# Sample index scores in four column groups, ScalarE's page numbers read before unit 0, and the top rounds split around unit 7's low part

**Profile.** One profiled execution on the slowest core, in us unless ns is written; L12 is line 12 of the kernel. 1 busy time (PEld: TensorE's weight loads), 2 busy tenths in 40 slices (PEclk: granted clock), 3 DMA queues, 4 the chain that ended last, 5 costly groups with the idle time before them and its releaser, 6 DMA issues.

```text
span 1204.5 us, 24770 instructions
## 1 busy us (share of the span) xinstructions
PE 1161.0 (96%) x9290; PEld 1067.3 (89%) x9294; DVE 891.1 (74%) x1759; ACT 558.5 (46%) x1012; POOL 91.6 (8%) x141
## 2 busy tenths in 40 slices
PE   8999988999999999999999999899999999999995
PEld 3959844589999999999999988699999999999995
DVE  2279999857899488586777667778896795795676
ACT  2342158744654353443334566645642443543334
POOL 4424400200000000000500000000000000000000
PEclk9999989999999999999999999899999999999998
DMA  7676580143223324233433211042223233233322
GB/s 213 176 223 221 154 261 15 45 136 105 70 70 115 94 75 138 70 106 106 157 104 107 73 57 53 12 149 70 71 71 123 87 106 92 85 106 105 90 86 71
DMA packets 62704, 128.45 MB, mean 107 GB/s; under 512 B 8027, under 2 KB 36859, under 8 KB 62475
## 3 DMA queue, kind: packets, MB, share of 16 engines
q1 hardware_dynamic: 52699, 114.38, 30.2%
q0 software_dynamic: 3360, 6.56, 1.8%
q10 hardware_dynamic: 6544, 6.17, 1.6%
HBM read 122.52 MB, written 5.86 MB: 107 GB/s over the span
## 4 chain that ended last, share of the span: by engine, by line
PE 79%; DVE 14%; ACT 2%; issue 2%; DMA 1%; SPq 1%; ACTq 0%; DVEq 0%
PE PS L718 34%; PE PS L915 20%; PE PS L750 12%; PE PS L1233 3%; PE PS L1045 2%; PE PS L1001 2%; PE PS L986 2%; PE PS L1015 1%; DVE SC L2480 1%; DVE MX L2478 1%; DVE PB L2306 1%; DMA KVR<-cacheV 1%; DVE MSK L2489 1%; SPq L479 1%; PE PS L1179 1%
## 5 line engine op out<-in xcount | busy, mean ns | idle before, releaser
L718 PE MATMUL PS<-XH,WHI 128*128 128x260 f32 x1088 | 221.8, 285 | 0.7 <-DVE XL L2349 0.7
L718 PE MATMUL PS<-XH,WLO 128*128 128x260 f32 x1088 | 219.4, 283 | 0.0
L718 PE MATMUL PS<-XL,WHI 128*128 128x260 f32 x1088 | 219.1, 283 | 0.0
L718 PEld LDWEIGHTS PS<-XH,WHI 128*128 128x128 f32 x1088 | 167.6, 189 | 5.9 <-issue 4.8
L718 PEld LDWEIGHTS PS<-XH,WLO 128*128 128x128 f32 x1088 | 167.8, 189 | 0.0
L718 PEld LDWEIGHTS PS<-XL,WHI 128*128 128x128 f32 x1088 | 167.4, 188 | 0.0
L1295 ACT ACTIVATE WHI<-WRAW 128x1024 fp32r<-128x1024 f32 x72 | 76.3, 1059 | 178.4 <-PE PS L718 136.3
L1826 DVE TENSOR_TENSOR WLO<-WRAW,WHI 128x1024 fp32r<-128x1024 f32 x64 | 79.3, 1238 | 98.8 <-ACT WHI L1295 98.7
L915 PE MATMUL PS<-HH,RNH 128*128 128x260 f32 x384 | 109.2, 284 | 2.4 <-DVE RNL L1966 2.4
L915 PE MATMUL PS<-HL,RNH 128*128 128x260 f32 x384 | 108.5, 283 | 0.0
L915 PE MATMUL PS<-HH,RNL 128*128 128x260 f32 x384 | 108.5, 283 | 0.0
(11 more groups left out here) (349 smaller groups left out, 2797.7 us busy)
## 6 DMA issues: line engine op xcount, KB each, us to landing
WRAW<-wall SPq DMA_DIRECT2D x168, 512.0 KB, 3.7
BT<-bias_skewed SPq DMA_DIRECT2D x16, 256.0 KB, 5.0
X<-xT SPq DMA_DIRECT2D x4, 520.0 KB, 6.9
X<-xT SPq DMA_DIRECT2D x1, 2080.0 KB, 11.3
yT<-X SPq DMA_DIRECT2D x8, 260.0 KB
KVB<-cacheK SPq DMA_DIRECT2D x16, 128.0 KB, 3.3
KVX<-cacheK SPq DMA_DIRECT2D x16, 128.0 KB, 3.2
KVB<-cacheK POOLq DMA_DIRECT2D x16, 128.0 KB, 3.9
```

Source lines behind the costliest of these rows:

```text
L718: mm = pe.matmul(PS[:, 2 * slot + g, 0:TG], tile, x[:, k, TG * g:TG * g + TG], start=(k == 0 and w is w_hi and x is hi), stop=(k == KT - 1 ...
```

**Starting point.**

| | before |
|---|---|
| median of 3 runs | 1205.24 us |
| profiled execution | 1206.22 us, span 1204.5 us |
| TensorE matmuls busy | 1161.0 us (96%) |
| VectorE busy | 891.1 us (74%) |
| ScalarE busy | 558.5 us (46%) |
| GpSimd busy | 91.6 us (8%) |
| mean DMA rate | 107 GB/s |
| mean granted TensorE clock | 0.991 |

**Task.**

```python
q, k, v, qi, ki, wi = a_project(x, w_in, idx_g, idx_b)   # qi: 8 index heads of 64; wi: 8 weights
keys_ki = concatenate([past_ki, ki], axis=1)             # 1024 + 1 keys for each of 8 samples
s = einsum('bqhe,bse->bqhs', qi, keys_ki)
score = einsum('bqhs,bqh->bqs', relu(s), wi) * IDX_SCALE
score = where(admissible, score, NEG)
_, idx = top_k(score, topk)          # 256 of 1025 keys for a sample, 128 for a prompt query
out = softmax(q @ k[idx] + bias) @ v[idx]
```

**Change tried.** The sample index scores no longer accumulate four products into 64 rows. Each of the four key blocks gets its own 32 columns of QB and writes its own 32 PSUM rows, of which 16 hold scores (8 heads of 2 samples) and 16 are zero; SR, WD and WB grow from 64 to 128 partitions, and the constant mask for WD is laid out to match. ScalarE reads its page numbers before the loop over units, where it had read them at unit 6 ahead of the rectifications. Of the ten top rounds that VectorE ran before unit 7's low part, six stay ahead of it and four follow it.

```diff
--- before.py
+++ after.py
@@ -203,7 +203,7 @@
 
 
 
-C_ID, C_ONE, C_CAUS, C_WIN, C_WD, C_BLK, C_SAM, C_END = 0, 128, 256, 384, 640, 704, 832, 840
+C_ID, C_ONE, C_CAUS, C_WIN, C_WD, C_BLK, C_SAM, C_END = 0, 128, 256, 384, 640, 768, 896, 904
 H_SEQ, H_DEC, H_WIN, H_END = 0, 640, 640 + 1025, 640 + 1025 + 128
 
 
@@ -216,7 +216,8 @@
     dist = i + P - np.arange(2 * P)[None, :]
     c[:, C_WIN:C_WIN + 2 * P] = np.where((dist >= 0) & (dist < P), 0.0, NEG)
     for b in range(DB):
-        c[b, C_WD + 8 * b:C_WD + 8 * b + 8] = 1.0
+        at = C_WD + 32 * (b // 2) + 8 * (b % 2)
+        c[b, at:at + IDXH] = 1.0
         c[NH * b:NH * b + NH, C_SAM + b] = 1.0
         c[NH * b + 1:NH * b + NH, C_BLK + NH * b:C_BLK + NH * b + NH] = 1.0
     h = np.concatenate([one_hot(511 - np.arange(640)), one_hot(PAST - np.arange(PAST + 1)),
@@ -280,7 +281,7 @@
         HL = place("HL", [P, KT, TOK], F32R)
 
         IK = place("IK", [P, 4, 1025], at=hw)
-        SR = place("SR", [HD, 1025], at=hw + 4104)
+        SR = place("SR", [P, 1025], at=hw + 4104)
         ORD = place("ORD", [P, 1025], at=hw + 4104)
         QB = place("QB", [P, 2176], at=hw + 4104 + 1032)
         PB = place("PB", [P, 3, 1024], at=hw)
@@ -350,12 +351,12 @@
         IGB = place("IGB", [P, 2, HD])
         SNK = place("SNK", [P, NH])
         SND = place("SND", [P, 1])
-        WB = place("WB", [HD, P])
+        WB = place("WB", [P, P])
         HSF = place("HSF", [P, 16])
         TF = place("TF", [P, 4])
         CNT = place("CNT", [P, 1])
         IND = place("IND", [P, 1])
-        WD = place("WD", [DB, HD])
+        WD = place("WD", [DB, P])
         PT = place("PT", [1, 64], I32)
         EPSC = place("EPSC", [P, 1])
         TBL = place("TBL", [P, 1])
@@ -1073,9 +1074,9 @@
                 pe.wait_ge(ikn_ready, 1)
                 for c0, c1 in spans:
                     for c in range(4):
-                        mm = pe.matmul(PSF[0:HD, 2048 + c0:2048 + c1],
-                                       QB[:, HD * c:HD * c + HD], IK[:, c, c0:c1],
-                                       start=(c == 0), stop=(c == 3))
+                        r = slice(32 * c, 32 * c + 32)
+                        mm = pe.matmul(PSF[r, 2048 + c0:2048 + c1], QB[:, r], IK[:, c, c0:c1],
+                                       start=True, stop=True)
                     mm.then_inc(ds_mm, 1)
 
             def sample_sums():
@@ -1105,7 +1106,7 @@
                                  CST[0:DB, 0:DB])
                     pe.wait_ge(wd_ready, 1)
                     pe.wait_ge(seq_ev, 1)
-                    pe.transpose(PS[0:HD, 6, 0:DB], WD[:], CST[0:DB, 0:DB]).then_inc(kit_mm, 1)
+                    pe.transpose(PS[:, 6, 0:DB], WD[:], CST[0:DB, 0:DB]).then_inc(kit_mm, 1)
                 if u == 5:
                     pe.wait_ge(kit_ev, 2)
                     pe.wait_ge(wb_ev, 1)
@@ -1663,6 +1664,8 @@
                                  ).then_inc(seq_ev, 1)
             act.wait_ge(kstat, 1)
             nc.scalar.activation(KSD[:], KMV[:, :, 1], ACT.Sqrt, bias=EPSC[:]).then_inc(ksd, 1)
+            act.wait_ge(pt_in, 16)
+            numbers = page_numbers(act, 2, V_HALF + V_LATE)
             items = [(t, h) for t in range(1, QT) for h in range(IDXH)]
             for u in range(STATIC_UNITS):
                 if u == 5:
@@ -1674,10 +1677,9 @@
                                              PS[:, 4 + n % 4, 0:(t + 1) * P], ACT.Relu
                                              ).then_inc(is_relu, 1)
                 if u == 6:
-                    numbers = page_numbers(act, 2, V_HALF + V_LATE)
                     for n, (c0, c1) in enumerate(((0, 512), (512, 1024), (1024, 1025))):
                         act.wait_ge(ds_mm, n + 1)
-                        nc.scalar.activation(SR[:, c0:c1], PSF[0:HD, 2048 + c0:2048 + c1],
+                        nc.scalar.activation(SR[:, c0:c1], PSF[:, 2048 + c0:2048 + c1],
                                              ACT.Relu).then_inc(ds_relu, 1)
                     act.wait_ge(ds_sum, 1)
                     nc.scalar.activation(DS[:], PSF[:, 2048:2048 + 1025], ACT.Copy,
@@ -1704,8 +1706,8 @@
                                          ).then_inc(kit_ev, 1)
                     nc.scalar.activation(
                         WB[:].rearrange("p (b h) -> p b h", b=DB),
-                        PS[0:HD, 6, 0:DB].rearrange("p (b o) -> p b o", o=1).broadcast_to(
-                            [HD, DB, NH]), ACT.Copy).then_inc(wb_ev, 1)
+                        PS[:, 6, 0:DB].rearrange("p (b o) -> p b o", o=1).broadcast_to(
+                            [P, DB, NH]), ACT.Copy).then_inc(wb_ev, 1)
                 if u == 3:
                     act.wait_ge(kid, 1)
                     act.dma_start(io["kip"], KID[:, 0:QT, 0, :]).then_inc(outs, 16)
@@ -2383,9 +2385,9 @@
             dve.wait_ge(nat_ev, 5)
             dve.wait_ge(cst_in, 16 * 10)
             V.tensor_copy(IDR[:], ident).then_inc(idr_ready, 1)
-            V.tensor_tensor(WD[:].rearrange("p (b h) -> p b h", b=DB),
-                            NAT[0:DB, 4:5, HD:HD + IDXH].broadcast_to([DB, DB, IDXH]),
-                            CST[0:DB, C_WD:C_WD + HD].rearrange("p (b h) -> p b h", b=DB),
+            V.tensor_tensor(WD[:].rearrange("p (b h) -> p b h", h=IDXH),
+                            NAT[0:DB, 4:5, HD:HD + IDXH].broadcast_to([DB, P // IDXH, IDXH]),
+                            CST[0:DB, C_WD:C_WD + P].rearrange("p (b h) -> p b h", h=IDXH),
                             ALU.mult).then_inc(wd_ready, 1)
             for t in range(5):
                 ins = V.bn_stats(KST[:, t, :], NAT[:, t, 0:HD])
@@ -2424,7 +2426,7 @@
 
                 dve.wait_ge(z_qb, 1)
                 dve.wait_ge(ev_act, 4)
-                qv = QB[:, 0:320].rearrange("p (c x) -> p c x", x=80)
+                qv = QB[:, 0:P].rearrange("p (c x) -> p c x", x=32)
                 for half in range(2):
                     for par in range(2):
                         src = UQ[HD * par:HD * par + HD, 0:4, SEQ:TOK].rearrange(
@@ -2490,8 +2492,9 @@
                                       accum_out=CNT[:]))
                 V.tensor_scalar(IND[:], CNT[:], TOPK_S - 0.5, None, ALU.is_ge).then_inc(r_ind, 1)
 
-            prompt_rounds(10)
+            prompt_rounds(6)
             low_part(7, 1)
+            prompt_rounds(4)
             dve.wait_ge(ds_ev, 1)
             for r in range(DIGITS):
                 if r:
```

**Estimate beforehand.** VectorE's ten rounds and low part ahead of the first count set the end, so 0 of TensorE's 5.4 us arrives; plus 1.4 us clock, minus 1 to 1.5 us low parts, sum about 0: 1205.0 us, range 1200.8 to 1208.5 us.

**After the run.** New time over old: 1.002, so close to no change.

The changed kernel takes 1207.47 us (median of 11 runs, 1204.88 to 1210.72 us) against 1205.48 us for the kernel before (11 runs): ratio 1.002, 95% interval 1.0011 to 1.003. It is slower by 2.0 us, a little but clearly. Its profiled execution took 1209.11 us, span 1207.4 us, mean granted clock 0.986; it is 1.6 us above the median, so its losses are probably larger than the usual ones.

A forecast was written before the change was run, and what follows sets the result against it.

The forecast's parts named there:

- the sum of the small terms: Around units 6 and 7: plus 1.4 us for the clock, minus 1 to 1.5 us for GpSimd's low parts, about 0.
- VectorE sets the time of the first digit: Before unit 7: VectorE's indicator stays at 98.8 us, so the digit product moves only from 99.40 us to about 99.0 us.
- none of the scores' gain reaches the end: Behind unit 6: TensorE's gain becomes a wait, the mask and value loads stay put, 0 of 5.4 us arrives.
- the scores' new time: Sample scores on TensorE: from 7.50 us to about 2.1 us, as the same shape in four column groups suggests.
- the page numbers: ScalarE reading 14 page numbers in its idle time before unit 0's eviction removes what would have become the wait.
- GpSimd's low parts: Coming earlier, they may miss tiny VectorE operations they now stretch to 0.67 us from 0.16 us: minus 1 to 1.5 us.
- strongest way to be slower: Clock low over more of unit 7, following digits late, page numbers delaying unit 2's high part: 1210 us; slower 0.11.
- The wait and the clock: At unit 7: TensorE waits some 4.9 us, about 4 us at half rate follow, VectorE hides part: plus 1.4 us.
- the stretch of the kernel before that the forecast pointed to: A stretch with 0.84 us of work in 3 us, around which the clock was granted at 0.81, then 0.50.

**Why the prediction was half right: the gain was lost as foreseen, the sum of the small terms was wrong.**

**The main cause.** In the first projection TensorE works in units of 96 matmuls, and from unit 7 on a tiny product at the start and in the middle of a unit turns VectorE's indicator into one digit of the sample's top-256 search. Dividing the sample scores into four column groups made TensorE 5.5 us faster ahead of that, where it only waits for VectorE. It stood idle for 6.55 us ahead of unit 7, its granted clock fell to 0.50, the 1.2 GHz level, and unit 7's first half ran at about half speed: 5.76 us between the first two digits instead of 3.08 us. VectorE, whose chain of counts leads to the sample mask, then waited 2.74 us for digits that had always been ready (1.47 us in a second execution). With useless matmuls put into that wait the clock there stayed full and the kernel took 1205.05 us, and with the old scores put back alone it took 1205.29 us, against 1205.48 us before the change and 1207.47 us with it; the unedited changed kernel, measured once more, took 1206.97 us.

**Right: VectorE sets the time of the first digit, and none of the scores' gain reaches the end.** The forecast was that ten top rounds (VectorE's search steps for the prompt) and one low part (VectorE's half of splitting unit 7's weights) still stand ahead of the first count, whatever their order, so that the first digit moves from 99.40 us to about 99.0 us. It ran at 99.64 us, and the 0.6 us between are less than the 1.2 us by which VectorE's first count came late (below). The forecast's list of VectorE's work leaves out 1.7 us of masking between the last index score and the first round, which changes nothing, as its times were read from the trace. With four of those rounds left out, the kernel took 1202.5 us, 4.5 us less than the changed kernel on the same chip (12 runs, 1200.12 to 1211.81 us). With them only moved behind the sample mask it took 1207.24 us: the mask was 4.9 us earlier after the cast than in the kernel before, but the queries behind the moved rounds were not, and TensorE idled 5.33 us there instead.

**Right: the scores' new time.** Forecast 2.1 us from the same shape in the attention; measured 1.97 us, from 7.50 us. The Trainium skill, TensorEngine Tiling (Array Packing), section Theoretical Speedup, gives up to 4 times where the small dimension is at most 32; 3.8 times was measured here.

**Right: the page numbers.** ScalarE's reading of the numbers of the value pages, moved ahead of the first unit, was said to be free there. ScalarE spends its time from 35.96 to 42.84 us there, TensorE was busy without a gap from 34 to 64 us in both kernels, and the kernel with only the numbers and the split rounds changed took 1205.29 us.

**Wrong: the sum of the small terms, "about 0".** The forecast added 1.4 us for the low clock, took off 1 to 1.5 us for GpSimd's low parts, and came to 1205.0 us, that is no change. 1207.47 us lies inside the range given (1200.8 to 1208.5 us), but the change is clear of its uncertainty on the slow side. The step that failed is this sum: the offset that was to cancel the clock's price didn't come, and one cost was missing. In the first trace of the changed kernel the terms are 2.74 us for the clock, 1.2 us for a late first count and minus 0.3 us, 3.6 us by sum against 3.5 us by which the mask came late; in the second trace the mask came 2.2 us late. The forecast's strongest way to be slower (1210 us, with 0.11 for any slowdown) was a clock that stays low over more of unit 7, so that the following digits are late; that is the way it went, at a smaller size: the first half of unit 7 and three digits.

- The wait and the clock. The wait was put at 4.9 us, the low clock at about 4 us and its price at 1.4 us, with VectorE's own round hiding the rest. The wait was 6.55 us and the price was 2.74 us in one trace and 1.47 us in another, so the term was half of what it was in the first and right in the second. The clock was back 6.4 us after the work in the first (at 106 us) and less than 4 us after it in the second. Unit 7's first half took 2.7 us longer in the first trace, where the forecast had 2 us, and VectorE's round could hide little of it: in the kernel before, the second digit was ready only 0.4 us before VectorE took it up. In the stretch of the kernel before that the forecast pointed to, TensorE's work came back at 163.24 us and the clock was still granted at 0.50 from 166 to 168 us, so that stretch too spoke for more than 4 us. The Trainium skill, TensorE: Matmul & The Clock Gate, section Part 1: The HAM clock gate, says that the throttled state is the default, that activity releases it, and that how many matmuls run slow differs between runs of one kernel. The traces agree: 0.50 in the wait, and 5.76 us against 4.78 us for the same work in two executions of the same kernel.
- GpSimd's low parts. They were to hit fewer of VectorE's tiny operations, for minus 1 to 1.5 us. Measured: minus 0.3 us, 2.5 us of stretching against 2.8 us. With the old scores put back it was 2.4 us, so not even these 0.3 us can be put down to the shorter scores.
- GpSimd's memset of QB (the tile of the sample's queries) was not in the sum at all. It is released by the last sample score, so it came 6 us earlier, to 85.45 us, and met VectorE's cast to bf16 at 85.72 us. The cast ended at 87.45 us, right behind the memset's end at 87.37 us, and the first count was late by 1.2 us. The Trainium skill, SBUF — State Buffer, section Who interferes with whom, says that VectorE and GpSimd share a port pair that one holds for a whole instruction, and that a cast can need it: by that rule the cast waits for the memset's end, and the trace agrees. Whether this shows in the median is open: a kernel with the memset held back and TensorE kept at work took 1205.59 us, one with TensorE kept at work alone 1205.05 us, and the second had missed the collision by 0.11 us in its trace.

**What to carry to other kernels.**

Before an engine is made faster, read which engine the chain of waits names at its next meeting point; if it is another one, the gain is idle time there, and on TensorE idle time can have a price of its own: here the first work behind it ran at half speed (5.76 us instead of 3.08 us) just when the other engine waited for its answer. Put the minus sign into the sum first: list everything that the faster operation releases (here a memset, page loads and an earlier high part) and look at what each will now run beside. If the wait can't be used for real work, cheap filler matmuls can hold the clock (here 1205.05 us instead of 1207.47 us), but they only bring back the time of before. The largest gain on the changed kernel came from taking work off VectorE (1202.5 us, with a wide scatter), and moving that work elsewhere on VectorE gave nothing (1207.24 us).

**What the runs showed of the hardware that was not expected.**

- The clock does not follow the length of the idle wait alone. With four rounds left out, TensorE waited 2.61 us ahead of the first digit and the clock was granted at 0.50 behind it; with the rounds moved behind the mask it waited 1.42 us there and the clock stayed at 1.00 from 92 to 98 us. The same two digits then lay 4.71 us apart (95.73 to 100.44 us) and 4.27 us (94.00 to 98.27 us), the latter with a 0.93 us wait for VectorE in it and at full clock. But ahead of the sample's attention products a wait of 0.37 us was followed by 0.50 from 146 to 149 us in the kernel with added matmuls, and one of 0.36 us by 1.00 in the kernel before. What decided between them was not found.
- A VectorE cast of 128 x 128 took 0.23 us alone and 1.70 to 1.73 us when a GpSimd memset had begun 0.27 to 0.35 us earlier; with the memset 0.11 or 0.27 us later than the cast it took 0.23 us. Top rounds beside the same memset kept their 0.98 us in the kernel before.
- Reading fourteen page numbers holds ScalarE for up to 5.8 to 6.9 us, in which the trace shows no instruction: from 85.3 to 91.08 us in the kernel before, and from 35.96 to 42.84 us in the changed one. In the kernel before, all three rectifications of the scores came in one piece at 91.08 us; in the changed one, without the numbers ahead of them, they began at 84.54 us while the scores still ran.
